# Merge stage of a hybrid encoder layer: gating an attention tile behind the reciprocal, and two sums of squares later on TensorE

## What was changed

In VectorE's order the gating of tile g - 2 moves from the end of round g to the place just behind the reciprocal of round g, ahead of the addition of squares and the normalization. In TensorE's order the sums of squares of groups 6 and 7 move from (tile 4, block 6) to (tile 5, block 0) and from (tile 6, block 0) to (tile 6, block 4). No instruction is added or taken away.

```diff
                         for g in range(1, GROUPS):
                             y_reciprocal(g)
+                            if g >= 2:
+                                gated(g - 2)
                             if g + 1 < GROUPS:
                                 add_squares(g + 1)
                             y_norm(g)
-                            if g >= 2:
-                                gated(g - 2)
                         gated(KB - 2)
                         gated(KB - 1)
...
-                        SUMS = {(0, 0): 2, (1, 3): 3, (2, 4): 4, (3, 5): 5, (4, 6): 6, (6, 0): 7}
+                        SUMS = {(0, 0): 2, (1, 3): 3, (2, 4): 4, (3, 5): 5, (5, 0): 6, (6, 4): 7}
```

## What the kernel has to compute

```python
yg = y.reshape(b, T, SSM_GROUPS, D_INNER // SSM_GROUPS)                     # 8 groups of 256 channels
yg = yg * lax.rsqrt(jnp.mean(yg * yg, axis=-1, keepdims=True) + NORM_EPS)
y_ssm = yg.reshape(b, T, D_INNER) * p['ssm_norm']
...
g_ssm, g_att = jnp.split(jax.nn.sigmoid(gates), 2, axis=-1)
merged = g_ssm * (y_ssm @ p['w_ssm_out']) + g_att * (y_att @ p['w_att_out'])
x = x + g1 * rmsnorm(merged @ p['w_out'], p['norm_mix_post'])
```

## The kernel as it stood

| | |
|---|---|
| measured time, median of 3 runs | 1334.9 us (1334.01 to 1334.97) |
| the profiled execution's own time | 1335.37 us |
| its span in the trace | 1333.3 us |
| TensorE matmul busy | 1267.4 us (95%) |
| VectorE busy | 852.4 us (64%) |
| ScalarE busy | 579.6 us (43%) |
| GpSimd busy | 481.1 us (36%) |
| granted TensorE clock, mean | 0.979 of full speed |

### Its profile

The page is one execution under the profiler, slowest core; times in us unless marked ns, Lnnn a source line. Parts: engine busy times, 40 slices in busy tenths (PEclk is TensorE's granted clock), DMA queues, the critical chain, the costliest instruction groups (busy, mean ns, idle before and its releaser), DMA issues. The chain is left out here.

```text
span 1333.3 us, 25029 instructions
## 1 busy us (share of the span) xinstructions
PE 1267.4 (95%) x10001; PEld 1196.3 (90%) x10001; DVE 852.4 (64%) x1475; ACT 579.6 (43%) x1178; POOL 481.1 (36%) x289
## 2 busy tenths in 40 slices
PE   3999999999999999999999999998899999999996
PEld 1789888989999999998998999986799999999996
DVE  4456248989898898984792001466798888751225
ACT  5423345545545455462642222353346666632221
POOL 0033233333332332332674343443342222445341
PEclk8999999999999999998999999998999999999998
DMA  9287443343433434333442323365122333324211
GB/s 375 86 293 228 117 144 97 111 138 105 124 119 107 129 99 126 117 99 99 170 156 77 89 86 89 115 246 204 35 64 86 106 95 96 96 81 127 80 48 67
DMA packets 78195, 164.12 MB, mean 123 GB/s; under 512 B 29600, under 2 KB 45632, under 8 KB 73712
## 3 DMA queue, kind: packets, MB, share of 16 engines
q1 hardware_dynamic: 78080, 162.52, 38.7%
HBM read 146.95 MB, written 16.01 MB: 122 GB/s over the span
## 5 line engine op out<-in xcount | busy, mean ns | idle before, releaser
L182 POOL TENSOR_TENSOR w_lo<-raw_w,w_hi 128x1024 fp32r<-128x1024 f32 x116 | 292.5, 2522 | 437.7 <-ACT w_hi L176 437.7
L203 PE MATMUL psum<-hp_hi,w_hi 128*128 128x256 f32 (+1 forms) x1236 | 375.8, 304 | 11.1 <-ACT qk L826 2.8
L203 PE MATMUL psum<-hp_lo,w_hi 128*128 128x256 f32 (+1 forms) x1236 | 359.8, 291 | 0.0
L203 PE MATMUL psum<-hp_hi,w_lo 128*128 128x256 f32 (+1 forms) x1236 | 359.8, 291 | 0.0
L203 PEld LDWEIGHTS psum<-hp_hi,w_hi 128*128 128x128 f32 x1236 | 237.1, 192 | 22.6 <-issue 12.2
L203 PEld LDWEIGHTS psum<-hp_lo,w_hi 128*128 128x128 f32 x1236 | 237.3, 192 | 0.9
L203 PEld LDWEIGHTS psum<-hp_hi,w_lo 128*128 128x128 f32 x1236 | 236.7, 192 | 0.0
L176 ACT ACTIVATE w_hi<-raw_w 128x1024 fp32r<-128x1024 f32 x118 | 124.5, 1056 | 227.7 <-PE psum L203 192.6
L1214 DVE SCALAR_TENSOR_TENSOR cv<-raw,gp_all,cv 128x548 f32<-128x548 f32 x96 | 93.0, 974 | 14.3 <-ACT cv L1096 12.3
L203 PE MATMUL psum<-y_hi,w_hi 128*128 128x272 f32 x256 | 74.3, 290 | 0.9 <-DVE mrg L1762 0.9
L203 PE MATMUL psum<-y_hi,w_lo 128*128 128x272 f32 x256 | 74.1, 289 | 0.0
(11 more groups left out here) (389 smaller groups left out, 3355.7 us busy)
## 6 DMA issues: line engine op xcount, KB each, us to landing
raw_w<-in_w_grp SPq DMA_DIRECT2D x58, 512.0 KB, 3.7
raw_w<-in_w_ffn_in SPq DMA_DIRECT2D x44, 512.0 KB, 3.6
raw_w<-in_w_ffn_out SPq DMA_DIRECT2D x22, 512.0 KB, 3.7
acs_b<-mem_acs SPq DMA_DIRECT2D x8, 1096.0 KB, 5.7
ada<-in_w_ada SPq DMA_DIRECT2D x8, 1024.0 KB, 16.0
ada_g<-in_w_ada SPq DMA_DIRECT2D x8, 1024.0 KB, 7.6
raw_w<-in_w_ssm SPq DMA_DIRECT2D x16, 512.0 KB, 3.5
ada_o<-in_w_ada SPq DMA_DIRECT2D x8, 1024.0 KB, 8.2
```

Of the source, the lines that this page charges most:

```text
L182: eng.tensor_tensor(flat(w_lo[self.hl_slot(n)]), raw_w[self.raw_slot(n)][:], flat(w_hi[self.hl_slot(n)]).bitcast(F32), ALU.subtract).then_ ...
L203: mm = pe.matmul(psum[:, 2 * s + h, 0:b - a], w, x[:, a:b], start=first and j == 0, stop=last and j == 2)
```

## On the chip

About level: a run takes 0.32% more time than it did.

The changed kernel takes 1338.82 us (median of 10 runs, 1336.84 to 1341.54), against 1334.95 us for the kernel before in the same comparison: a ratio of 1.0032, 95% interval 1.0022 to 1.0042. (A ratio here is an estimate over the runs and need not equal the quotient of the two medians, here 1.0029.) By the medians it is 3.9 us slower. The profiled execution took 1339.77 us, with a span of 1337.9 us and a mean granted clock of 0.979, as before.

What follows compares the result with a forecast made beforehand. In the merge stage's attention product VectorE's gating was taken to bound TensorE. Earlier gating removes waits and a slow stretch, the last round returns most: last gating 1.8 us earlier to 0.3 us later, 1333.8 us, range 1331.6 to 1335.4.

Steps and rivals of the forecast that it cites:

- the start of tile 7: Last attention tile: starts at 708.4 to 709.7 us instead of 710.99, after root, reciprocal and gating of tile 5, 5.1 us.
- The clock: Ahead of tile 7: after an idle of 2.75 us instead of 1.27 the clock falls again, another 1.7 us lost.
- the waits before tiles 5 and 6: TensorE's waits for gated evictions ahead of these attention tiles, 0.4 and 2.0 us, were to go.
- the slow stretch of tile 6: Stretch at a granted clock of 0.83, to go with the second wait, about 1.7 us.
- the price in the loop of the squares: VectorE: the added 0.71 us of gating costs little, fitting into time in which squares stand still beside GpSimd's weight split.
- the price of the sums' new places: Tile 6: seventh sum comes 4 blocks, 3 us, later, while the tile starts about 1 to 2.5 us earlier.
- the last gating: End of the merge stage's gating: 1.8 us earlier to 0.3 us later; if the clock holds, 1.2 to 3.5 us earlier.
- The strongest way to the slower side: Early round: addition of squares misses its gap beside GpSimd, next sum 2.5 us late, clock falls twice, 1337.8 us.
- The chance of 0.05 for slower: Whole kernel: chance 0.05 of slower, against 0.77 for within 0.2% and 0.18 for faster by over 0.2%.

## Afterwards

### Why the prediction was wrong

In this part "root 7" is ScalarE's root for group 7, "tile 7" the last attention tile, and "the stage" the stretch from TensorE's sum of squares of group 2 to the first SSM matmul.

**The main cause.** The kernel became 3.9 us slower because the seventh sum of squares was moved 4 blocks later in TensorE's order. Both things that the last attention tile waits for stand behind the root that needs this sum: VectorE's gating of tile 5 and the split weights of tile 7, the weights 1.4 us later than the gating. With the rest of the change kept and this one sum put back, the kernel took 1331.88 us where the kernel before took 1333.66 on the same chip, and the stage took 58.84 us instead of 64.47. Of these 5.6 us, 3.0 us are the later start of tile 7 and 2.7 us its slower clock (9.80 us from its start to the SSM product, instead of 7.14). Taking only the weights out from behind root 7 gave back 2.6 of the 5.6 us (the stage took 61.89 us); the other 3.0 us are the gating, which came late with the same root, and the clock behind that gap.

**The step that failed: the start of tile 7.** The prediction let root 7, reciprocal and gating of tile 5 follow the seventh sum, and started tile 7 at 708.4 to 709.7 us with the end of that gating. It took the gating for the last thing that tile 7 waits for. It was one of two. The other is a chain through two further queues: ScalarE takes root 7, makes the high part of group 6 and only then that of the weights of tile 7; GpSimd makes the low part of group 6 and only then that of these weights. In every kernel that kept this order tile 7 started 6.4 to 6.5 us after root 7 began, while the gating ends 4.9 us after it if it stands right behind the reciprocal. When the weights were taken out of this chain, tile 7 started 4.98 us after root 7, at the end of the gating, and the kernel was 1.0 us slower than before by the medians instead of 3.9. In the trace of the kernel before the two were tied, the weights ready at 710.85 us and the gating done at 710.93 us, so the waits named VectorE alone. The change moved one of the two forward, and could win only as far as the other let it.

Counted from the start of the stage, the predicted start of tile 7 is 50.99 to 52.29 us. It was 54.67 us in the change and still 53.20 us with the weights out of the way. So 1.5 us of the miss are the weights of tile 7; the 0.9 us that remain are the start of tile 6, below.

**The clock: the mechanism was right, its size was not.** The prediction let the clock fall after an idle of 2.75 us and charged 1.7 us. With the weights taken forward the idle was 2.75 us, and tile 7 took 1.5 us longer than at full clock, close to that. But in the change the idle was 4.22 us, and tile 7 ran at 1.2 GHz for 5.8 us (a matmul every 0.227 us instead of 0.125), 2.65 us lost. With 32 matmuls put into that gap, tile 7 ran at full clock, and the stage took 61.88 us instead of 64.47. The Trainium skill, "TensorE: Matmul & The Clock Gate", section "What's actually happening", says that the clock has two levels, 1.2 and 2.4 GHz, and follows how busy TensorE has been recently. The trace agrees: 272 columns took 0.227 us in the slow stretch and 0.125 us in the fast one, and the clock held when the gap was filled.

**What was right: the gating belongs behind the reciprocal.** The prediction had the waits before tiles 5 and 6 go and the slow stretch of tile 6 with them. The waits for the gating went, and tile 6 ran at a granted clock of 1.00; but an idle of 1.27 us was left ahead of tile 6, for its weights. With the gating moved alone the kernel was 2.7 us faster than before (1330.84 against 1333.58 us), and the stage 2.8 us shorter.

**What was set too low: the price in the loop of the squares.** The prediction said that the added 0.71 us costs this loop little. With the gating moved alone the addition ahead of the sum of group 4 took 2.91 us beside GpSimd's weight split instead of 1.19 us, TensorE waited 1.08 us for it, and this sum came 1.24 us later in the stage (18.11 us instead of 16.87), those of groups 5 and 6 1.34 us later. What tiles 6 and 7 won was more than that, so the kernel still gained. The gating itself, with one operand in PSUM, took 0.71 us as always. The Trainium skill, "SBUF — State Buffer", section "Who interferes with whom", says that a VectorE instruction with two SBUF inputs contends with a GpSimd instruction that reads SBUF, and that one with at most one SBUF input, outside the two-port modes, does not. By this the gating should run at its own speed beside GpSimd and the addition should wait for it; the trace agrees, with 0.71 and 2.91 us.

**What was underrated: the price of the sums' new places.** The prediction saw that sum 7 comes 3 us later in tile 6, but set against it an earlier start of tile 6, by 1 to 2.5 us. Tile 6 started only 0.25 us earlier in the stage (43.27 us after the sum of group 2 instead of 43.52), because its weights, too, were split behind a root, that of group 6, which the later sixth sum held back:

```profile
701.50 0.36 PE L203 MATMUL psum<-hq_hi,w_hi 128*128 128x272 f32 x1 [1.27 <-POOL w_lo L182]
```

With the gating moved alone tile 6 started at 42.38 us, as it did in the change with only the sixth sum put back. With the two sums moved alone the kernel was 8.7 us slower. With the change but the sixth sum put back it was still 3.1 us slower, and its stage 1.0 us shorter than that of the change (63.46 instead of 64.47 us), so the sixth costs about 1 us and the seventh the rest.

**A slip in the sum.** A start of tile 7 that is 1.3 to 2.6 us earlier, less 1.7 us for the clock, ends the last gating 0.9 us earlier to 0.4 us later, where the prediction has 1.8 us earlier to 0.3 us later. This is small beside the failed step.

**The strongest way to the slower side** was given as an addition that misses its gap beside GpSimd, with the next sum 2.5 us late, two falls of the clock and 1337.8 us. The time is near the measured one, but by luck. That addition was late, yet the next sum came only 1.24 us late and TensorE's clock stayed at 1.00 up to tile 7; the one fall came from the seventh sum.

The chance of 0.05 for slower and the range up to 1335.4 us followed from the failed step: with the gating as the only bound, the last round could give back little more than what the gating had won.

### What to carry to other kernels

Before an instruction is moved later, follow everything that stands behind its consumers in their in-order queues, also work for other data: here a sum of squares that came 3 us later carried the weights of another tile with it through ScalarE's and GpSimd's queues. A trace names only the last of several releasers; for each wait that a change is to remove, look up when the other inputs of the waiting instruction were ready (the weights, 0.08 us before the gating), since that is all that can be won. And count an idle gap of the matmul engine together with the clock behind it: 4.2 us of idle cost another 2.7 us.

### What was not expected of the hardware

The cost of the slow clock behind a gap is not a fixed price of the gap. After 4.22 us of idle the last attention tile lost 2.65 us in the change and 2.6 us in the change with the sixth sum put back, but after 4.28 us with the two sums moved alone only 1.55 us (8.70 us up to the SSM product instead of 7.15), as much as after 2.75 us with the change and the weights split early (8.69 us). Why the loss differs is open; each figure is from one trace. After an idle of 1.97 us in the kernel before, the clock fell too (the matmuls behind it started every 0.227 us), while after 1.27 or 1.28 us ahead of the last tile (in the kernel before, with the gating moved alone, and with the seventh sum put back) that tile ran at full clock.
